# The gated input stage (PLE) moved into the MLP's buffers, with the MLP's last epilogues between its first tiles

## The diff under test

The PLE stage loses its own scope and the barrier ahead of it. Its five buffers become parts of hidT, and each operation that first writes into them waits for the earlier accesses of hidT (the new `war` argument). The epilogues of the MLP's half 1 are called one after each token tile of PLE half 0. In `norm_T` without normalization the cast of h moves from VectorE to ScalarE, and the copy out of PSUM from ScalarE to VectorE.

```diff
-    def op(self, eng, fn, r=(), w=(), inc=True):
-        self._wait(eng, self._deps(r, w))
+    def _war(self, keys):
+        evs = []
+        for k in keys:
+            if k in self.lastw:
+                evs.append(self.lastw[k])
+            rd = self.readers.get(k)
+            if rd:
+                evs.extend(rd.items())
+        return evs
+
+    def op(self, eng, fn, r=(), w=(), inc=True, war=()):
+        self._wait(eng, self._deps(r, w) + self._war(war))
...
             else:
-                S.op('dve', lambda: nc.vector.tensor_copy(out=xs[j][:, :], in_=h[:, t, :]), r=[("h", t)], w=[("xs", j)])
+                S.op('act', lambda: nc.scalar.copy(out=xs[j][:, :], in_=h[:, t, :]), r=[("h", t)], w=[("xs", j)])
...
             else:
-                S.op('act', lambda: nc.scalar.copy(out=dst, in_=pt), r=[bkey(6 + j)], w=[(dkey, t - t0)])
+                S.op('dve', lambda: nc.vector.tensor_copy(out=dst, in_=pt), r=[bkey(6 + j)], w=[(dkey, t - t0)], war=war)
...
-            pre_evs = [load_w(wbA, "wbA", wg_d[l][:, 0:512], 512), load_w(wbB, "wbB", wg_d[l][:, 512:1024], 512)]
-            for t8 in range(8):
-                epi(1, t8)
-            S.barrier(exclude=pre_evs)
-
-        with ExitStack() as es5:
-            hT = es5.enter_context(nc.sbuf_tensor("hT_%d" % l, [128, 8, 1024], BF16))
...
-            S.dma('pool', pbf[:, :, :], p_d[l].rearrange("(t p) k -> p t k", p=128), w=["pbf"])
-            S.dma('pool', wpp[:, :, :], wp_d[l].rearrange("(kc p) c -> p kc c", p=128), w=["wpp"])
+            load_w(wbA, "wbA", wg_d[l][:, 0:512], 512)
+            load_w(wbB, "wbB", wg_d[l][:, 512:1024], 512)
+
+            hT = hidT[:, 0:8, :]
+            pbf = hidT[:, 8:12, :].rearrange("p a (b c) -> p (a b) c", c=256)
+            pT = hidT[:, 12:16, :].rearrange("p (a b) c -> p a (b c)", a=2)
+            wpp = hidT[:, 16:18, :]
+            sgm = hidT[:, 18:20, :].rearrange("p a c -> p (a c)").bitcast(F32).rearrange("p (a c) -> p a c", a=2)
+            S.dma('pool', pbf, p_d[l].rearrange("(t p) k -> p t k", p=128), w=["pbf"], war=["hidT"])
+            S.dma('pool', wpp, wp_d[l].rearrange("(kc p) c -> p kc c", p=128), w=["wpp"], war=["hidT"])
...
-            for hf in range(2):
-                norm_T(hT, "hT", 8 * hf, 8, None, False)
+            def ple_half(hf, between=None):
+                norm_T(hT, "hT", 8 * hf, 8, None, False, war=["hidT"])
                 for t8 in range(8):
...
+                    if between is not None:
+                        between(t8)
+
+            ple_half(0, between=lambda t8: epi(1, t8))
+            ple_half(1)
```

More of the change, by code:

```diff
@@ L82, in op, with dma @@
         return ins
-    def dma(self, q, out, in_, r=(), w=()):
+    def dma(self, q, out, in_, r=(), w=(), war=()):
         half = NDS // 2
@@ L89, in dma @@
         sn = 'dma%d' % i
-        evs = self._deps(r, w)
+        evs = self._deps(r, w) + self._war(war)
         if self.cnt[sn] > 0:
@@ L203, in build, with norm_T @@
         S.dma('sp', h[:, 4 * g:4 * g + 4, :], xv[:, 4 * g:4 * g + 4, :], w=[("h", t) for t in range(4 * g, 4 * g + 4)])
-    def norm_T(dstT, dkey, t0, nt, gcol, do_norm):
+    def norm_T(dstT, dkey, t0, nt, gcol, do_norm, war=()):
         if do_norm:
@@ L714, in build @@
                 S.op('act', lambda: nc.scalar.copy(out=pT[:, :, t * 128:(t + 1) * 128], in_=pt[:, 0:2, :]),
-                     r=[bkey(6 + t % 2)], w=[("pT", t)])
-            for hf in range(2):
-                norm_T(hT, "hT", 8 * hf, 8, None, False)
+                     r=[bkey(6 + t % 2)], w=[("pT", t)], war=["hidT"])
+            def ple_half(hf, between=None):
+                norm_T(hT, "hT", 8 * hf, 8, None, False, war=["hidT"])
                 for t8 in range(8):
@@ L720, in build @@
                     for nb_, (wb, wk) in enumerate([(wbA, "wbA"), (wbB, "wbB")]):
-                        gb = 0 + nb_ * 2 + (t % 2) * 0
                         gb = (t % 2) * 2 + nb_
@@ L727, in build @@
                         S.op('act', lambda: nc.scalar.activation(out=sgm[:, s2, :], in_=bank(gb), func=AF.Sigmoid),
-                             r=[bkey(gb)], w=[("sgm", s2)])
+                             r=[bkey(gb)], w=[("sgm", s2)], war=["hidT"])
                         mm_acc(bank(pb), bkey(pb), [pT[:, kc, t * 128:(t + 1) * 128] for kc in range(2)],
```

## The computation

```python
        xn = rmsnorm(h, pre_mlp_g[i])
        f = jnp.square(jax.nn.relu(xn @ w_mlp_in[i])) @ w_mlp_out[i]
        h = h + rmsnorm(f, post_mlp_g[i])
        h = h + jax.nn.sigmoid(h @ w_ple_gate[i]) * (p[i] @ w_ple_proj[i])
```

## Where the time went without the edit

| what | value |
|---|---|
| time, median of 3 runs | 2780.84 us (2774.43 to 3048.16) |
| time of the profiled execution | 2777.73 us |
| its span, slowest core | 2776.7 us |
| TensorE (PE) busy | 2218.3 us, 80% |
| ScalarE (ACT) busy | 1112.6 us, 40% |
| VectorE (DVE) busy | 920.7 us, 33% |
| chain that ended last: PE, ACT, DVE, issue, DMA | 69%, 13%, 6%, 6%, 4% |

### Profiler output for the unedited kernel

One profiled execution on the slowest core, in us unless ns is written; L12 is line 12 of the kernel. 1 busy time (PEld: TensorE's weight loads), 2 busy tenths in 40 slices (PEclk: granted clock), 3 DMA queues, 4 the chain that ended last, 5 costly groups with the idle time before them and its releaser, 6 DMA issues.

```text
span 2776.7 us, 54455 instructions; the slowest of 8 cores (2758.4 to 2776.7 us)
## 1 busy us (share of the span) xinstructions
PE 2218.3 (80%) x21728; PEld 1498.6 (54%) x21728; DVE 920.7 (33%) x1332; ACT 1112.6 (40%) x1910; POOL 133.1 (5%) x127
## 2 busy tenths in 40 slices
PE   1767498988798999993956766889987979999765
PEld 0423177767343994693433334577653459649732
DVE  1534312233643105303644332322255430250244
ACT  4454355555434114203364543554454340241232
POOL 0000000000000000110000000000000001001000
PEclk9988699999989999996978878999998989999878
DMA  6100221011246575683030002111102547556613
GB/s 149 16 4 5 26 26 23 11 32 17 31 54 73 51 77 76 66 75 54 1 35 8 8 1 40 20 15 26 32 1 39 76 46 78 77 76 68 73 23 122
DMA packets 240056, 120.15 MB, mean 43 GB/s; under 512 B 182048, under 2 KB 234432, under 8 KB 239808
## 3 DMA queue, kind: packets, MB, share of 16 engines
q0 software_dynamic: 223824, 91.81, 29.1%
q1 hardware_dynamic: 15984, 24.86, 2.8%
HBM read 200.07 MB, written 8.39 MB: 75 GB/s over the span
## 4 chain that ended last, share of the span: by engine, by line
PE 69%; ACT 13%; DVE 6%; issue 6%; DMA 4%; ACTq 0%; DVEq 0%; SPq 0%; POOLq 0%
PE pp L245 53%; PE pp L631 4%; PE pp L575 4%; PE pp L585 3%; ACT ebf L578 2%; ACT junk L208 2%; PE pp L394 2%; PE pp L223 2%; PE pp L572 1%; DMA wbA<-w_in 1%; ACT rs L604 1%; DMA h<-x 1%; DVE tmp L254 1%; DMA pbf<-p 1%; DVE mixT L607 1%
## 5 line engine op out<-in xcount | busy, mean ns | idle before, releaser
L663 DVE SCALAR_TENSOR_TENSOR hidT<-pp,tmp 128x512 bf16<-128x512 f32 x256 | 177.0, 692 | 460.4 <-ACT tmp L661 456.1
L661 ACT ACTIVATE tmp<-pp 128x512 f32<-128x512 f32 x256 | 151.5, 597 | 286.0 <-PE pp L245 230.9
L245 PE MATMUL pp<-wbA,hidT 128*128 128x128 bf16 x4096 | 234.0, 220 | 6.5 <-DVE hidT L663 4.0
L245 PEld LDWEIGHTS pp<-wbA,hidT 128*128 128x128 bf16 x4096 | 231.8, 98 | 7.9 <-issue 7.9
L245 PE MATMUL pp<-x2T,wbA 128*128 128x512 bf16 x1024 | 228.9, 384 | 3.4 <-DVE x2T L228 3.0
L245 PE MATMUL pp<-wbB,hidT 128*128 128x128 bf16 x4096 | 231.3, 219 | 0.0
L245 PEld LDWEIGHTS pp<-wbB,hidT 128*128 128x128 bf16 x4096 | 229.4, 98 | 0.0
L578 ACT ACTIVATE ebf<-pp 128x512 bf16<-128x512 f32 (+1 forms) x304 | 172.7, 587 | 136.4 <-PE pp L575 131.7
L245 PE MATMUL pp<-xnT,wbB 128*128 128x512 bf16 x832 | 203.8, 405 | 29.1 <-ACT scr L396 28.5
L223 PE MATMUL pp<-ident_sb,xs 128*128 128x128 bf16 x768 | 88.0, 287 | 172.5 <-ACT xs L217 145.0
L245 PE MATMUL pp<-x2T,wbB 128*128 128x512 bf16 x1024 | 224.9, 379 | 0.7 <-DVE hidT L663 0.3
(11 more groups left out here) (125 smaller groups left out, 2724.8 us busy)
## 6 DMA issues: line engine op xcount, KB each, us to landing
wbA<-w_mlp_in POOLq DMA_DIRECT2D x16, 1024.0 KB, 9.9
wbB<-w_mlp_in POOLq DMA_DIRECT2D x16, 1024.0 KB, 10.7
wbA<-w_mlp_out POOLq DMA_DIRECT2D x16, 1024.0 KB, 11.0
wbB<-w_mlp_out POOLq DMA_DIRECT2D x16, 1024.0 KB, 11.1
h<-x SPq DMA_DIRECT2D x4, 2048.0 KB, 22.1
out<-h SPq DMA_DIRECT2D x4, 2048.0 KB, 15.5
wbB<-w_in POOLq DMA_DIRECT2D x30, 256.0 KB, 4.5
et<-bias_tab SPq DMA_DIRECT2D x40, 128.0 KB, 2.1
```

Of the source, the lines that this page charges most:

```text
L245: S.op('pe', lambda: nc.tensor.matmul(ps, lhsT=lhs_list[i], rhs=rhs_list[i], start=(i == 0), stop=(i == n - 1)), r=rkeys, w=[pskey], inc=( ...
L661: S.op('act', lambda: nc.scalar.activation(out=sqr[:, s2, :], in_=bank(b), func=AF.Square), r=[bkey(b)], w=[("sqr", s2)])
L663: S.op('dve', lambda: nc.vector.scalar_tensor_tensor(out=hidT[:, fb * 4 + fc, tg * 512:(tg + 1) * 512], in0=bank(b), scalar=0.0, in1=sqr[: ...
```

## Forecast, written ahead of the run

The prediction saw no engine full where the change acts, but a chain of waits, with half 0 becoming VectorE-bound. 18 us less 13.5 gave about 4.5 per layer, 9 for two: 2770 us, between 2745 and 2790; within 2%: 0.93.

## Timing with the edit

The kernel needs nearly the same time, 0.23% less.

The changed kernel takes 2771.84 us, the median of 38 runs, against 2776.21 us for the kernel before in the same series. The ratio is 0.9977, with a 95% interval of 0.9970 to 0.9985: some 6 us less, and clear of noise. (Some runs of either kernel were disturbed and up to some 270 us longer; the two medians, 4.4 us apart, count them, the ratios and the times of the experiments do not.) The two profiled executions, 2778.33 us after and 2777.73 us before, do not show the gain; it is found in the stretch that the change touches.

The account below looks back on a forecast made before the run.

Parts of the forecast that it names:

- The early load of p: Wait after the second MLP product: p lands about 20 us after the product's end instead of 38, about 18 us off per layer.
- Half 0 bound by VectorE: PLE half 0 with an epilogue per tile: VectorE about 5.7 us against TensorE's 4.34, plus 11 us for eight tiles.
- The rival: PLE half 0: operations run serially, about 8 us per tile, 29 us lost per layer, about 2806 us; no separate chance given.
- The last epilogue ahead of half 1's copies: Opening of PLE half 1: the last epilogue stands ahead of the copies that open it, plus 2.5 us.
- the sum: Whole change: 18 us won less 13.5 paid back, about 4.5 us per layer, 9 us for two layers.
- The swap of cast and copy: Swapping the engines of cast and copy was claimed to change next to nothing.

## Review

### Why the prediction was right

The forecast was no change beyond 2%, at 2770 us; the time was 2771.84 us, and by the ratio 0.23% under the kernel before.

**The main cause.** The change starts the load of p some 24 us earlier, and spends what that wins on the epilogues, which it puts between the tiles of half 0, where VectorE and ScalarE have no room, instead of into the wait for p, where both stand still. Per layer the wait, from the end of the second MLP product to the first transpose of p, fell from 35.6 to 16.4 us, and half 0, the gate and projection products of the first eight token tiles, rose from 35.6 to 47.0. With the eight epilogues moved under the load of p, and nothing else altered, half 0 was back at 35.6 us, the wait stayed at 16.7, and the kernel took 2739.91 us, 0.987 of the kernel before on the same chip.

**The early load of p, some 18 us per layer.** Right: 19.2. That it would land about 20 us behind the product, because it stands behind the load of the second half of the gate's weights, was near: 16.4 us as a median, 19.7 at most. With p issued ahead of that load the wait was 11.4 us. The Trainium skill's "DMA: Bandwidth & Descriptors", section "Two DMAs through the same engine are not ordered", says that descriptors within one queue of one DMA engine start in order though they need not finish in it; the 5 us between the two orders agree with the first half, and nothing here tests the second.

**Half 0 bound by VectorE, 5.7 us per tile, plus 11 us.** Right: 5.80 us per tile, plus 11.4. The busy times could not show it, 39.1 us of VectorE beside 39.2 of ScalarE. The runs did: with a gate function that needs no table switch half 0 was still 45.2 us and a tile on VectorE 5.79, with half of the columns of the epilogue's VectorE work left out half 0 was 43.2, with both 37.8. That ScalarE, with two table loads per tile, comes close to the same sum was right too: 5.4 to 5.5 us per tile.

**The rival, table loads, square root, reciprocal and residual sum one after another, for 8 us per tile and 2806 us.** Not met: the table loads, the square root and the reciprocal of a tile run beside VectorE's work, and only the residual operations follow them. The Trainium skill's "ScalarE: Activation LUTs", section "What ACT_TABLE_LOAD costs", bears on this rival: it gives 1283 ns for the load and 1380 ns more for a drain at each switch. By that, as an estimate, two switches alone are 5.3 us, and with the sigmoids (1.2), the square with its read (1.24) and the root (0.3) a tile would be 8.1 us. The load is 1283 ns here as well, but the next function starts 0.01 us behind it, and a whole tile with two switches was 5.49 us on a full ScalarE: no drain beside the load is seen, and the measurement decides.

**The last epilogue ahead of half 1's copies, plus 2.5 us.** The opening of half 1, in which h is transposed, grew by 1.9 us; with the epilogues under the load it was 2.9 us shorter than in the changed kernel. So the cost was of that size, but the step holds a second thing that it did not name, TensorE's clock. Over eight cores and two layers the opening was granted 1.00 in nine of sixteen cases before the change, in none after it (0.53 to 0.71), and in ten with the epilogues under the load. In that last kernel it took 8.8 to 9.1 us at 1.00, with a median of 8.8, and 9.9 to 10.5 at 0.64 to 0.69, with a median of 10.1. By these, as an estimate, some 1.3 of the 2.9 us are the clock, and the rest is the epilogue.

**Half 1 itself, which the sum left out.** It is 1.0 us longer, and nearly all of that is a table load: behind the last epilogue's square root the first sigmoid of half 1 has to bring back its table (1.28 us), and TensorE waits 0.75 us behind it. Where the first eight products of half 1 took 1.89 us, their time at the full clock, half 1 took 35.4 to 35.6 us; in the kernel whose gate needs no table it took 34.5 to 34.7 us in such cases, as it did before the change. A lower clock comes on top in some cases: the eight products took up to 3.20 us, with a median of 1.94. The prediction counted the table loads within the tiles and not this one.

**The swap of cast and copy, next to nothing.** Right on balance, wrong for its parts: it costs 1.7 us at the first transposes, where the casts now stand behind the sixteen copies of pT on ScalarE, and saves 1.6 at the opening of half 1. With the swap undone the stages were 16.3 and 13.4 us instead of 18.0 and 11.8.

**The sum.** 4.5 us per layer were forecast. The stages give 19.2 for the wait, less 2.1 for the transposes, 11.4 for half 0, 1.9 for the opening and 1.0 for half 1, or 2.8; the measured 6 us for two layers agree with that. That 2770 us came within 2 us of the time is in part luck: the forecast took 9 us off a time before of 2777.73 to 2780.84 us, the kernel before has 2776.21 us in the longer series, and the change won 6.

### What to carry to other kernels

Work that is moved off the path needs a place where its engines idle, not merely another engine's busy time to run beside: the same eight epilogues cost 11 us between the tiles and some 4 us in the stages behind them (the clock among it), and nothing under the load. Where two engines are equally busy, cut the work of each by itself and then of both; the step from the single cuts (1.8 and 3.8 us) to both (9.2) is what shows two limits lying close together. A transfer that the next stage starts with belongs ahead of one that it needs later in the same queue (the wait fell from 16.4 to 11.4 us). The two mends, the epilogues under the load and p issued first, were not tried together.

### What the runs showed of the hardware

TensorE's clock fell behind a stretch in which it was never idle for long. In half 0 of the changed kernel (first layer, slowest core) it waited 1.3 to 1.9 us in each tile after the first and had the full clock, 2.4 GHz, to the end. In the opening of half 1, which begins with 2.55 us of idle time (2.66 before the change), the mean granted clock was 0.53, so nearly all of it ran at 1.2 GHz. The sixteen openings of each kernel (eight cores, two layers):

| kernel | TensorE busy in half 0, median us | openings at 1.00 | granted clock of the others |
|---|---|---|---|
| before | 34.9 of 35.6 | 9 | 0.72 to 0.84 |
| epilogues under the load | 34.9 of 35.6 | 10 | 0.64 to 0.83 |
| no table switch, and half of VectorE's epilogue | 35.8 of 37.8 | 0 | 0.63 to 0.84 |
| changed kernel | 36.1 of 47.0 | 0 | 0.53 to 0.71 |

The opening of the third kernel on its slowest core, as a window:

```profile
1334.30:1345.40 11.10, 7.18 (x65) 5.66 (x65) 7.71 (x13) 9.32 (x11) 0.00 (x0) 0.67 0.01 1
```

Where TensorE stalled in half 0 no opening kept the full clock; where it hardly did, some lost it too, so such stalls are not the only cause. Moving work into a TensorE stage so that it stalls a little may thus cost the next stage too, here some 1.3 us in the opening by the estimate above, and up to 1.3 us in the first eight products of half 1. That the stalls of half 0, and not the opening's own waits, bring the clock down was not tried by itself.
